# A hybrid decoder step on one core: more value slots, a fourth side bank, and another order of the last mixing steps

### What does this kernel compute?

```python
def decoder_layer(x, lp, attend, ...):
    x = x + 0.5 * swiglu(rmsnorm(x, ffn1_norm), ffn1_w_gate, ffn1_w_up, ffn1_w_down)     # 2048 -> 5504 -> 2048
    m, st = token_mix(rmsnorm(x, mix_norm), ...)
    x = x + m
    x = x + 0.5 * swiglu(rmsnorm(x, ffn2_norm), ffn2_w_gate, ffn2_w_up, ffn2_w_down)

def token_mix(xn, ...):
    q, k, v, f_raw, z, xbc, dt_raw, g_raw, u_raw = split(xn @ w_in)
    att = attend(q, k, v, log_sigmoid(f_raw + fox_b_f))   # prompt: causal, with decay; samples: over 8 paged rows each of
                                                          # 1024 past keys and values, pages of 128 x 512, and the new ones
    xs, bm, cm = split(silu(causal_conv(xbc)))
    y, ssd_state = ssd_scan(xs, softplus(dt_raw + ...), ...)   # 16 heads; the samples start from state_ssd
    yg = (y * silu(z)) in 2 groups of 512 channels
    ssd_out = yg * rsqrt(mean(yg * yg) + 1e-6) * ssd_norm      # the "mean", "root" and "norm" steps, one for each group
    hs = rglru(causal_conv(u_raw), ...)
    return concat([att, ssd_out, hs * gelu(g_raw)]) @ w_out
```

### What does the change do?

- Value pages: a table made while the kernel is built gives each page a slot among twelve, the one used longest ago or a fresh one. Four are the old ring, four the place of `bias` (from page 36 on), three parts of `kvn` and one `spare`, which lies over `sq`. A step's four pages count on one semaphore, three semaphores taking turns.
- Key step one puts its third and fourth transposed page in value slots instead of `kvn`; the wait for the stored keys and values moves from its third page to the third page of step two.
- Side banks: a table picks the bank used longest ago; from the first `turn_x` job on bank 4 is the fourth.
- Output product: tile n goes to bank (n + 1) % 2 instead of n % 2, and of the two first tiles the first waits for one input tile less to be taken.
- Order: the last unit step directly follows the one before it, and the second half's scaling, mean, states, root, norm and rounding are interleaved anew with the last output tiles.
- Two semaphores of half weight tiles are shared with others of the same use (not shown).

```diff
@@ -218,6 +218,8 @@
+    spare = over("sq", "spare", [P, 512])
     bank = [ctx.enter_context(nc.psum_tensor(f"bank{i}", [P, 512], F32)) for i in range(8)]
@@ -315,9 +317,9 @@
     STEPS += [("unit", next(units)), ("sum_prompt", 7), ("norm", 0, 0), ("unit", next(units)), ("norm", 0, 1)] + out()
-    STEPS += [("unit", next(units)), ("round", 0, 0), ("decay_x",)] + out() + [("round", 0, 1)] + [("unit", u) for u in units]
-    STEPS += [("ys_scale", 1)] + out() + [("ys_turn", 1), ("state", 0)] + out() + [("mean", 1), ("state", 1)] + out()
-    STEPS += [("root", 1), ("norm", 1, 0), ("norm", 1, 1), ("round", 1, 0), ("round", 1, 1)]
+    STEPS += [("unit", next(units)), ("round", 0, 0)] + [("unit", u) for u in units] + [("ys_scale", 1)] + out()
+    STEPS += [("ys_turn", 1), ("round", 0, 1), ("decay_x",)] + out() + [("mean", 1), ("state", 0)] + out()
+    STEPS += [("root", 1), ("norm", 1, 0), ("state", 1)] + out() + [("norm", 1, 1), ("round", 1, 0), ("round", 1, 1)]
@@ -341,56 +343,72 @@
+    SIDE, side_jobs, side_last = {}, [0, 0, 0, 0], [-4, -3, -2, -1]
+    for name, j in JOB.items():
+        banks = range(3 if j < JOB["x", 0, 0] else 4)
+        r = min(banks, key=lambda q: side_last[q])
+        SIDE[name] = r, side_jobs[r]
+        side_jobs[r], side_last[r] = side_jobs[r] + 1, j
     def page_of(u):
...
-    def key_slot(r):
-        return kts[:, r, :] if r < 2 else kvn[:, r - 2, 0:512]
-    def value_slot(u):
-        w = u - 32
-        if w < 0:
-            return u % VRING, u // VRING + 1
-        slot = w % (2 * VRING)
-        return slot, w // (2 * VRING) + 1 + (32 // VRING if slot < VRING else 0)
+    def key_slot(n, r):
+        if r < 2:
+            return kts[:, r, :]
+        return kvn[:, r - 2, 0:512] if n else vpages[:, r, :]
+    def value_home(slot):
+        if slot < 2 * VRING:
+            return vpages[:, slot, :]
+        return kvn[:, slot - 2 * VRING, 512:] if slot < 10 else kvn[:, 2, 0:512] if slot == 10 else spare[:]
+    value_last, VALUE = {}, []
+    for u in range(8 * PAGES):
+        young = [s for s in range(12) if s not in value_last and (s < VRING or s >= 2 * VRING or u >= 36)]
+        slot = young[0] if young else min(value_last, key=value_last.get)
+        VALUE.append((slot, value_last.get(slot)))
+        value_last[slot] = u
...
     def side(*name):
-        return bank[5 + JOB[name] % 3]
+        r = SIDE[name][0]
+        return bank[5 + r if r < 3 else 4]
...
-        j = JOB[name]
-        if j >= 3:
-            pe.wait_ge(sem(f"side_read{j % 3}"), j // 3)
+        r, before = SIDE[name]
+        if before:
+            pe.wait_ge(sem(f"side_read{r}"), before)
         return side(*name)
     def side_done(*name):
-        return sem(f"side_done{JOB[name] % 3}")
+        return sem(f"side_done{SIDE[name][0]}")
     def side_read(*name):
-        return sem(f"side_read{JOB[name] % 3}")
+        return sem(f"side_read{SIDE[name][0]}")
...
-        eng.wait_ge(side_done(*name), JOB[name] // 3 + 1)
+        eng.wait_ge(side_done(*name), SIDE[name][1] + 1)
         return side(*name)
...
-        eng.wait_ge(side_read(*name), JOB[name] // 3 + 1)
-    def load_page(eng, buf, slot, name, u):
+        eng.wait_ge(side_read(*name), SIDE[name][1] + 1)
+    def load_page(eng, page_to, slot, name, u):
...
         page = eng.value_load(pid[0:1, at:at + 1], min_val=0, max_val=POOLP - 1)
-        eng.dma_start(buf[:, slot, :], I[name][0].rearrange("n s h d -> (n s) (h d)")[bass.ds(page * PAGE, PAGE), :])\
+        eng.dma_start(page_to, I[name][0].rearrange("n s h d -> (n s) (h d)")[bass.ds(page * PAGE, PAGE), :])\
             .then_inc(sem(f"{name}_loaded{slot}"), 16)
@@ -401,7 +419,7 @@
-    UP1 = seg["up", 1, 0]
+    UP1, EARLY = seg["up", 1, 0], 4
     HALF = KT * P // 2
@@ -541,13 +559,16 @@
-                    w = u - 32
-                    if 4 <= w < 8:
+                    slot, before = VALUE[u]
+                    if before is not None:
+                        sp.wait_ge(sem("vpage_used"), before + 1)
+                    elif slot < VRING:
+                        sp.wait_ge(sem("kts_used"), 1)
+                    elif VRING <= slot < 2 * VRING:
                         sp.wait_ge(sem("scores_read"), 2)
-                    elif w >= 8:
-                        sp.wait_ge(sem("vpage_used"), u - 2 * VRING + 1)
-                    elif u >= VRING:
-                        sp.wait_ge(sem("vpage_used"), u - VRING + 1)
+                    elif slot >= 2 * VRING:
+                        sp.wait_ge(sem("kv_stored"), 16 * 7)
+                        take(sp, "pv", H_ATT // 2 - 1)
@@ -568,11 +589,11 @@
                             for u in range(4):
-                                load_page(sp, kpage, u, "cache_k", u)
+                                load_page(sp, kpage[:, u, :], u, "cache_k", u)
                     elif what == "values":
...
                             value_page_free(u)
-                            load_page(sp, vpages, value_slot(u)[0], "cache_v", u)
+                            load_page(sp, value_home(VALUE[u][0]), i % 3, "cache_v", u)
                     elif what == "hist":
@@ -1010,7 +1031,7 @@
                         m = pe.matmul(bank[2 + pg // 4][32 * r:32 * r + 32, pg % 4 * P:(pg % 4 + 1) * P], qblk[:, r, p, :],
-                                      key_slot(r)[:, p * P:(p + 1) * P], start=p == 0, stop=p == 3)
+                                      key_slot(n, r)[:, p * P:(p + 1) * P], start=p == 0, stop=p == 3)
                 m.then_inc(sem("kts_used"), 1)
@@ -1035,7 +1056,7 @@
                 if first and part == 0 and n < 2:
-                    pe.wait_ge(sem("in_taken"), IN_TILES)
+                    pe.wait_ge(sem("in_taken"), IN_TILES - 1 + n)
                 else:
@@ -1047,7 +1068,7 @@
                         rhs = [x[:, k, :] for x in (m_hi, m_lo)]
-                    last = products(bank[n % 2][:, 0:N], (OUT0 + n) % 2, k, 8, *rhs)
+                    last = products(bank[(n + 1) % 2][:, 0:N], (OUT0 + n) % 2, k, 8, *rhs)
                 last.then_inc(sem("w_used"), 1)
@@ -1142,13 +1163,10 @@
                         copied(pe, "pt", i // PAGES, 2)
+                    pe.wait_ge(sem(f"cache_v_loaded{i % 3}"), 64 * (i // 3 + 1))
                     for r in range(4):
-                        slot, loads = value_slot(4 * i + r)
-                        pe.wait_ge(sem(f"cache_v_loaded{slot}"), 16 * loads)
-                    for r in range(4):
-                        slot, loads = value_slot(4 * i + r)
                         pe.matmul(bank[4][32 * r:32 * r + 32, :], pts[:, pg * P + 32 * r:pg * P + 32 * r + 32],
-                                  vpages[:, slot, :], start=pg == 0, stop=False).then_inc(sem("vpage_used"), 1)
+                                  value_home(VALUE[4 * i + r][0]), start=pg == 0, stop=False).then_inc(sem("vpage_used"), 1)
                     if pg == PAGES - 1:
@@ -1480,11 +1498,11 @@
                             act.wait_ge(sem("kts_used"), i)
-                        if u == 2:
+                        if u == 6:
                             act.wait_ge(sem("kv_stored"), 16 * 7)
-                        act.copy(key_slot(u % 4), src[:, :]).then_inc(side_read("kt", u), 1)
+                        act.copy(key_slot(i, u % 4), src[:, :]).then_inc(side_read("kt", u), 1)
                         if u + 4 < 4 * 2 * PAGES:
-                            load_page(act, kpage, u % 4, "cache_k", u + 4)
+                            load_page(act, kpage[:, u % 4, :], u % 4, "cache_k", u + 4)
                 elif what == "max":
@@ -1857,7 +1875,7 @@
                 dve.wait_ge(sem("x_back"), 16)
-            dve.tensor_tensor(xT[:, n, :], xT[:, n, :], bank[n % 2][:, 0:N], ALU.add).then_inc(sem("x_added"), 1)
+            dve.tensor_tensor(xT[:, n, :], xT[:, n, :], bank[(n + 1) % 2][:, 0:N], ALU.add).then_inc(sem("x_added"), 1)
@@ -2226,7 +2244,7 @@
                     lo(OUT0 + KT, it * 4, j, 8)
-                    add_x(OUT0 + KT - 1 + j + it * 4, (j - 1) % 2, 0, it * 4 + (XO0 + j), it * 4 + (j - 1), 1.0)
+                    add_x(OUT0 + KT - 1 + j + it * 4, j % 2, 0, it * 4 + (XO0 + j), it * 4 + (j - 1), 1.0)
                     split_x(2, it * 4 + (j - 2))
```

More of the change, by code:

```diff
@@ L936, in up_pair @@
                 if halves:
-                    pe.wait_ge(sem("lo_half"), j + 1)
+                    pe.wait_ge(sem("lo_early"), EARLY + j + 1)
                 else:
@@ L1361, in hi_half @@
             act.copy(half_of(whi, i % 2, 1 - late), half_of(wraw, i % LOADS, late))\
-                .then_inc(sem("hi_done" if late else "hi_half"), 1)
+                .then_inc(sem("hi_done" if late else "hi_early"), 1)
         def row_square(b):
@@ L1768, in lo_half @@
             else:
-                dve.wait_ge(sem("hi_half"), j + 1)
+                dve.wait_ge(sem("hi_early"), EARLY + j + 1)
             dve.tensor_tensor(half_of(wlo, i % 2, 1 - late), half_of(wraw, i % LOADS, late),
```

(2 more changed lines are left out.)

### Where does the old version spend its time?

How to read it: one execution, slowest core, us unless ns; L and a number is a source line. 1 busy time by engine, 2 the same in 40 slices (tenths; PEclk the granted TensorE clock), 3 DMA queues, 4 the chain that set the end, 5 groups by cost and what they waited for, 6 DMA issues and landing times.

```text
span 2242.4 us, 42077 instructions
## 1 busy us (share of the span) xinstructions
PE 2201.1 (98%) x17100; PEld 2152.5 (96%) x17100; DVE 1184.0 (53%) x1494; ACT 825.8 (37%) x803; POOL 186.1 (8%) x246
## 2 busy tenths in 40 slices
PE   8999999999999999999999999999999999999998
PEld 8999999999999999988887889999999999999998
DVE  6555445454445557556535666555444554445554
ACT  5333233333333344345444445433323333233333
POOL 1510000000000031100000632000000000000022
PEclk9999999999999999999999999999999999999999
DMA  8765566656665567666976666666556665666553
GB/s 234 160 170 161 159 168 169 165 151 171 167 166 155 156 155 206 185 190 179 288 215 178 188 186 186 174 166 166 159 162 169 164 164 158 169 163 165 154 156 100
DMA packets 696453, 386.55 MB, mean 172 GB/s; under 512 B 18280, under 2 KB 677900, under 8 KB 695768
## 3 DMA queue, kind: packets, MB, share of 16 engines
q1 hardware_dynamic: 683464, 363.32, 59.4%
q10 hardware_dynamic: 8768, 15.77, 2.2%
q0 software_dynamic: 4112, 5.94, 1.2%
HBM read 373.86 MB, written 11.13 MB: 172 GB/s over the span
## 4 chain that ended last, share of the span: by engine, by line
PE 89%; DVE 3%; DMA 2%; ACT 2%; issue 2%; SPq 1%; POOL 0%; ACTq 0%; DVEq 0%; POOLq 0%
PE bank L895 29%; PE bank L897 28%; PE bank L896 28%; DMA vpages<-cache_v 2%; PE bank L958 1%; DVE wlo L1755 1%; SPq L392 1%; SPq L393 1%; PE bank L1150 1%; ACT whi L1352 1%; PE bank L1096 0%; PE bank L1012 0%; PE bank L833 0%; ACT ps L1468 0%; DVE ynat L2332 0%
## 5 line engine op out<-in xcount | busy, mean ns | idle before, releaser
L895 PE MATMUL bank<-xn_hi,whi 128*128 128x288 f32 x3536 | 1053.8, 298 | 8.6 <-DVE xn_lo L1745 3.4
L896 PE MATMUL bank<-xn_hi,wlo 128*128 128x288 f32 x3536 | 1045.2, 296 | 0.0
L897 PE MATMUL bank<-xn_lo,whi 128*128 128x288 f32 x3536 | 1041.8, 295 | 0.0
L1755 DVE TENSOR_TENSOR wlo<-wraw,whi 128x2048 fp32r<-128x2048 f32 (+3 forms) x335 | 716.0, 2137 | 403.8 <-ACT whi L1352 403.3
L1352 ACT CAST whi<-wraw 128x2048 fp32r<-128x2048 f32 (+3 forms) x335 | 594.1, 1773 | 755.4 <-PE bank L897 746.7
L895 PEld LDWEIGHTS bank<-xn_hi,whi 128*128 128x128 f32 x3536 | 664.8, 188 | 17.2 <-issue 11.8
L897 PEld LDWEIGHTS bank<-xn_lo,whi 128*128 128x128 f32 x3536 | 667.9, 189 | 0.0
L896 PEld LDWEIGHTS bank<-xn_hi,wlo 128*128 128x128 f32 x3536 | 666.1, 188 | 0.1
L895 PE MATMUL bank<-h_hi,whi 128*128 128x288 f32 x1376 | 410.9, 299 | 0.0
L896 PE MATMUL bank<-h_hi,wlo 128*128 128x288 f32 x1376 | 408.8, 297 | 0.0
L897 PE MATMUL bank<-h_lo,whi 128*128 128x288 f32 x1376 | 406.8, 296 | 0.0
(11 more groups left out here) (378 smaller groups left out, 1173.9 us busy)
## 6 DMA issues: line engine op xcount, KB each, us to landing
wraw<-ffn_w_gate SPq DMA_DIRECT2D x85, 1024.0 KB, 6.0
wraw<-ffn_w_up SPq DMA_DIRECT2D x85, 1024.0 KB, 5.9
wraw<-ffn_w_down SPq DMA_DIRECT2D x64, 960.0 KB, 5.7
wraw<-w_in SPq DMA_DIRECT2D x40, 1024.0 KB, 6.3
wraw<-ffn_w_down SPq DMA_DIRECT2D x32, 832.0 KB, 5.3
vpages<-cache_v SPq DMA_DIRECT2D x64, 256.0 KB, 4.0
wraw<-w_out SPq DMA_DIRECT2D x64, 256.0 KB, 3.5
kpage<-cache_k ACTq DMA_DIRECT2D x60, 256.0 KB, 4.0
```

Source lines behind the costliest of these rows:

```text
L895: pe.matmul(out, hi, rhs_hi, start=nth == 0, stop=False)
L896: pe.matmul(out, lo, rhs_hi, start=False, stop=False)
L897: return pe.matmul(out, hi, rhs_lo, start=False, stop=nth == nk - 1)
L1755: dve.tensor_tensor(tile_ap(wlo, s, nk), tile_ap(wraw, (base + j) % LOADS, nk), tile_ap(whi, s, nk).bitcast(F32), ALU.subtract).then_inc(s ...
```

### How long did it take before?

| what | before |
| --- | --- |
| time, median of 3 runs | 2241.28 us (2239.4 to 2245.78) |
| the profiled execution's own time | 2243.55 us |
| its span in the trace | 2242.4 us |
| TensorE products (PE), busy | 2201.1 us, 98% |
| weight loads (PEld), busy | 2152.5 us, 96% |
| VectorE (DVE), busy | 1184.0 us, 53% |
| ScalarE (ACT), busy | 825.8 us, 37% |
| GpSimd (POOL), busy | 186.1 us, 8% |
| mean granted TensorE clock | 0.995 of full speed |
| memory traffic | 172 GB/s over the span |

### What did the forecast say?

TensorE was taken as the bound, busy 98% of the span, so only its waits between products counted. 5.5 + 2.3 + 2.5 + 2.7 - 1.0 = 12.0 us off 2241.3 gave 2229.3 us; predicted 2229.5, range 2223 to 2237.

### Faster or slower?

The changed kernel takes 2219.46 us (median, 2219.12 to 2220.71) against 2243.53 us for the kernel before, with one more run of it taken beside (2239.4 to 2252.7).

A forecast was written before the change was run, and what follows sets the result against it.

The forecast's parts named there:

- Value pages: Mixing stage: more slots let cache_v pages be requested about a tile earlier; 5.5 of 7.0 us of waits back.
- Key step one: Mixing stage: ScalarE's wait for stores goes; 1.3 us before the transposes and about 1.0 us of wlo waits, 2.3 us.
- Fourth side bank: From the turning of x on: waits of 1.5, 1.1, 1.1 us look like unread-bank claims; 2.5 of 3.7 gained.
- The tail: Mixing stage's end: earlier mean removes 2.1 us m_lo wait, output bank swap about 0.6 us; 2.7 gained, 1.0 lost.
- The loss of 1.0 us for the last two units standing side by side: Mixing stage's end: the last two units, now back to back, were to cost 1.0 us.
- the swap of the output banks: Mixing stage's end, output tiles: swapping their two banks was to give about 0.6 us.
- The slower side: Value steps: earlier pages share DMA with weight tiles, 1 us wlo wait in each of 16; about 2251 us, chance 0.03.

### Why was the prediction right in direction and half in size?

The forecast was 12.0 us faster, as a sum of waits that go; the kernel became 24 us faster. In the profiled executions the 23.9 us are 14.7 us of waits in the mixing stage, 8.0 us by which TensorE was busy for less time with the same products, and 1.2 us behind the last product, which the change doesn't explain. The main cause of the difference from the forecast is the 8.0 us: the sum priced a wait of TensorE by its length alone.

- **The step that failed: no term for the clock.** The prediction said that only what makes TensorE wait between two products counts, and went from waits straight to time. TensorE's clock has two levels, and behind some waits it runs at the lower one for a while. In the kernel before it did so in four stretches of the mixing stage, up to 8.5 us of full-speed time; in the changed kernel in one, 1.7 us. TensorE's busy time fell by 8.0 us (2201.1 to 2193.1 us) for the same 17100 products. With five waits of 17.2 us in all put into an otherwise full stage of the changed kernel, its busy time rose by 7.8 us on top, and the time by 25.5 us, with the clock low behind four of the five: waits do make the clock fall, though not each time. A small rest of the 8.0 us, 2.1 us by estimate, is that TensorE loses some 0.16 us beyond the length of a wait even without a fall, and has 13 waits fewer. The mean granted clock of before, 0.995, stood in the table; the missing 0.5% of 2242 us is 11 us (some 2.4 of them behind the last product) and was not asked about.
- **Waits: 14.7 us less, where 12.0 were summed.** Most of the waits named did go, the sizes were too small, and one was put on the wrong part.
- **Value pages, forecast 5.5 of 7.0 us.** All 7.0 us went. With the extra slots alone taken back the kernel took 2226.37 us, 6.9 us more than the 2219.46 us of the whole change, with 6.3 us of the waits and a fall of the clock of 1.7 us behind the longest of them, of 2.0 us.
- **Key step one, forecast 2.3 us, by the wrong rows.** The forecast took it from the wait of 1.3 us for kts and part of the waits for wlo. The wait for kts is 1.3 us with either place of the keys, so it never hung on the stores. What ScalarE's stop for the stores delayed was the next step's transposes: with the keys back in their old place TensorE stood 1.75 and 1.37 us there, and the kernel took 2223.66 us, 4.2 us more. In the profiled execution 1.5 us of that come from the first feed-forward stage, which the keys have no part in, and 2.7 us from the keys.
- **Fourth side bank, forecast 2.5 us.** With three banks again the kernel took 2223.74 us, 4.3 us more, and the waits behind h0t (1.5 us) and lseg (1.2 and 1.1 us) were back; TensorE stood 3.3 us longer in sum, since a wait for mseg (1.3 us) went.
- **The tail, forecast 2.7 - 1.0 us.** The gain from the earlier mean was right: with the old order the wait of 2.1 us for m_lo was back, and the kernel took 2222.97 us, 3.5 us more, with a fall of the clock of 1.7 us behind that wait. The loss of 1.0 us for the last two units standing side by side didn't come; they show no wait, and it was the old order that had one of 1.3 us for wlo behind the last unit. The new order does cost 1.0 us, but elsewhere: the first state product waits that long for xsn. That the number is the same is luck. Of the 0.6 us for the swap of the output banks nothing is seen: the first output tile, which stood 1.25 us before, stands 1.53 us after, for its weights.
- **The slower side** said that pages asked for earlier would hold back the weight tiles, 1 us in each of 16 value steps. Waits for wlo over the mixing stage were 3.6 us before and 3.8 us after: nothing of it came.

The four parts taken back alone sum to 6.9 + 4.3 + 4.2 + 3.5 = 18.9 us. What is left of the 22 to 24 us, 3 to 5 us, isn't attributed: the bank swap wasn't run alone, and which waits make the clock fall differs from run to run. The four prices aren't clean either: two of the four profiled executions, those with the keys and the order taken back, were 1.5 us late from the first stage on. At the place of the keys the clock had fallen behind waits of 0.7 and 1.4 us in the kernel before, and did not behind 1.75 and 1.37 us with the keys put back. So how much of the clock's share belongs to which part stays open; that it belongs to the waits is what the put-in waits show.

The Trainium skill, page "TensorE: Matmul & The Clock Gate", Part 1, states that the gate knows only two levels, 1.2 and 2.4 GHz, the lower one after idleness. The trace agrees on the levels: the stretch from 1587 to 1593 us, behind a put-in wait of 4.90 us, shows a granted clock of 0.50, with products of 288 columns starting 0.24 us apart, against 0.133 us in full stretches, and means between 0.5 and 1 are shares of the two.

### What carries over to other kernels?

Price a wait of TensorE by its length and by what follows: compare its busy time between two traces with the same products, and if it differs, look for stretches in which the granted clock is below full and at the wait ahead of each. In the mixing stage and the second feed-forward stage of these kernels the clock fell behind eight of the nine waits of about 2 us or more, for 1.7 us at most times and some 3 us behind the two longest, so taking away the longest single waits paid more than their length; seventeen short ones (up to 1 us between full tiles) cost about 0.16 us on top and no fall. A fall is not sure, though: the wait of 2.1 to 3.4 us before the first weight tile of the kernel brought one in only two of nine traces. So count it as a chance, and compare the first stage of two traces before giving a difference to a change behind it. Read a wait's cause from what would release it before putting it on a part of the change: a row that stays to the tenth in the trace after (here kts, 1.3 us) never hung on it.

### What was not expected of the hardware?

- A wait does not always bring a fall. Of three put-in waits of 2.46 us, each between full tiles, two did; that of 1.8 us for h0t in the mixing stage did in all six traces that have it; one and the same wait of 3.4 us before the first weight tile did in the run with the old order, and did not in the kernel before, the changed kernel and two others; waits of 1.3 and 1.5 us close together, which several of these kernels share at about 1237 us, brought one in the three runs with put-in waits and none in the changed kernel or in those with the value slots, the keys or the order taken back.
- This shows in the times. Further runs of the kernel before took 2237.14 us at a mean clock of 0.997 and 2246.64 us at 0.993: 0.4% of clock is 9 us, and the two differ by 9.5 us. Over 28 of its executions time and clock go together (correlation -0.75). The changed kernel spread less, 2219.12 to 2220.71 us, but over four executions only.
- GpSimd's copies of 128 x 288 float32 had no one duration. The put-in copies of a tile onto itself mostly took 0.43 us by the profile, but the fifth of six in a row 2.34 us, both times. The 1.30 us that the page before has for copies of that shape, from another tile, is a mean of 0.71, 1.38 and 1.81 us. Why is not shown.
